# A 32-byte tile behind the small tiles: the start of the later on-chip buffers, modulo 128

**Profiler page.** How to read it: one execution, slowest core, us unless ns; L and a number is a source line. 1 busy time by engine, 2 the same in 40 slices (tenths; PEclk the granted TensorE clock), 3 DMA queues, 4 the chain that set the end, 5 groups by cost and what they waited for, 6 DMA issues and landing times.

```text
span 2581.1 us, 41875 instructions
## 1 busy us (share of the span) xinstructions
PE 2543.9 (99%) x13328; PEld 2188.4 (85%) x13328; DVE 1380.2 (53%) x2073; ACT 1308.9 (51%) x2190; POOL 1016.2 (39%) x749
## 2 busy tenths in 40 slices
PE   8999999999999999999999999999999999999999
PEld 7999998777888888888899999987778888888887
DVE  3114675176556567873241156742766566777732
ACT  4335775275555554334353367743755555533342
POOL 3444221238787760001124443201487787400011
PEclk9999999999999999999999999999999999999999
DMA  4111000223233248431111110003133333573312
GB/s 157 46 49 42 27 2 18 90 66 122 78 110 117 78 156 297 131 106 42 37 44 44 47 36 28 10 18 114 50 106 105 94 106 105 173 276 115 98 49 82
DMA packets 179770, 223.85 MB, mean 87 GB/s; under 512 B 7952, under 2 KB 110736, under 8 KB 179632
## 3 DMA queue, kind: packets, MB, share of 16 engines
q1 hardware_dynamic: 179040, 219.66, 26.8%
q0 software_dynamic: 592, 2.46, 0.3%
HBM read 169.08 MB, written 55.36 MB: 87 GB/s over the span
## 4 chain that ended last, share of the span: by engine, by line
PE 93%; DVE 2%; issue 2%; ACT 1%; POOL 1%; DMA 0%; ACTq 0%; DVEq 0%; SPq 0%; POOLq 0%
PE ps L2045 10%; PE ps L2046 10%; PE ps L2047 10%; PE ps L2409 10%; PE ps L2412 10%; PE ps L2411 10%; PE ps L2433 6%; PE ps L2435 6%; PE ps L2254 6%; PE ps L2434 6%; PE ps L2205 3%; PE ps L2235 3%; PE ps L2180 2%; PE ps L2084 1%; DMA h<-in_x 0%
## 5 line engine op out<-in xcount | busy, mean ns | idle before, releaser
L823 POOL TENSOR_TENSOR w_hl<-w_raw,w_hl 128x1024 fp32r<-128x1024 f32 x84 | 201.6, 2400 | 1025.6 <-ACT w_hl L998 1025.6
L2045 PE MATMUL ps<-w_hl,xT 128*128 128x384 f32 (+1 forms) x1280 | 463.0, 362 | 1.3 <-DVE xT L1524 1.1
L2047 PE MATMUL ps<-w_hl,xT 128*128 128x384 f32 (+1 forms) x1280 | 459.8, 359 | 0.0
L2046 PE MATMUL ps<-w_hl,xT 128*128 128x384 f32 (+1 forms) x1280 | 459.7, 359 | 0.0
L998 ACT ACTIVATE w_hl<-w_raw 128x1024 fp32r<-128x1024 f32 x84 | 89.1, 1061 | 431.6 <-PE ps L2047 403.9
L2045 PEld LDWEIGHTS ps<-w_hl,xT 128*128 128x128 f32 x1280 | 240.1, 188 | 25.8 <-DVE xT L1524 3.2
L2047 PEld LDWEIGHTS ps<-w_hl,xT 128*128 128x128 f32 x1280 | 240.1, 188 | 23.5
L2046 PEld LDWEIGHTS ps<-w_hl,xT 128*128 128x128 f32 x1280 | 240.2, 188 | 22.0
L1541 DVE TENSOR_REDUCE q_sum<-sq 128x384 f32 x80 | 44.2, 553 | 271.9 <-ACT sq L1054 271.9
L1853 DVE SCALAR_TENSOR_TENSOR ps<-c_up,ccols,ps 128x1023 f32<-128x1023 f32 x84 | 107.8, 1283 | 152.4 <-ACT ps L1308 152.4
L1114 ACT ACTIVATE probs<-scores,neg_max 128x192 f32<-128x192 f32 (+5 forms) x256 | 144.3, 565 | 36.2 <-DVE neg_max L1613 35.5
(11 more groups left out here) (271 smaller groups left out, 6272.9 us busy)
## 6 DMA issues: line engine op xcount, KB each, us to landing
ad_raw<-v_rows SPq DMA_DIRECT2D x70, 512.0 KB, 3.7
raw_a<-in_w_up SPq DMA_DIRECT2D x44, 512.0 KB, 5.0
raw_g<-in_w_up SPq DMA_DIRECT2D x44, 512.0 KB, 5.2
v_rows<-c_up SPq DMA_DIRECT2D x22, 1024.0 KB, 4.4
w_raw<-in_w_qkv SPq DMA_DIRECT2D x48, 384.0 KB, 3.2
wd_main<-in_w_down SPq DMA_DIRECT2D x30, 512.0 KB, 7.7
v_rows<-hc_g SPq DMA_DIRECT2D x22, 512.0 KB, 5.0
w_raw<-in_w_o SPq DMA_DIRECT2D x16, 512.0 KB, 3.3
```

The lines of the kernel that those rows point to most:

```text
L823: nc.gpsimd.tensor_tensor(w_hl[:, slot % 2, 1, :], w_raw[:, slot % 2, :], w_hl[:, slot % 2, 0, :].bitcast(F), ALU.subtract) \
L2045: nc.tensor.matmul(dst, lhs[:, k, 0, cols], wh, start=first, stop=False)
L2046: nc.tensor.matmul(dst, lhs[:, k, 0, cols], wl, start=False, stop=False)
L2047: return nc.tensor.matmul(dst, lhs[:, k, 1, cols], wh, start=False, stop=last)
```

**Old kernel.**

- median of 3 executions: 2586.57 us (2586.46 to 2590.55)
- the profiled execution, its own time (span): 2581.1 us
- TensorE matmuls (PE): 2543.9 us busy, 99% of the span, 13328 instructions
- TensorE weight loads (PEld): 2188.4 us busy, 85%
- VectorE (DVE), ScalarE (ACT), GpSimd (POOL): 1380.2, 1308.9, 1016.2 us busy
- DMA: 223.85 MB, mean 87 GB/s
- granted TensorE clock, mean: 1.000

**Computes.**

```python
def reference(x, p, ...):
    h = x                                         # (1, 1024, 1024)
    for i in range(2):
        hn = rmsnorm(h, attn_norm[i])
        aq, ak, av, bq, bk, bv = split(hn @ w_qkv[i])            # 2304 columns
        ya = sliding_window_sink_attention(aq, ak, av, ...)      # 8 heads, 2 key heads, of 64
        yb = chunked_relpos_attention(bq, bk, bv, ...)           # 8 heads of 64
        h = h + concat([ya, yb]) @ w_o[i]
        a, g = split(conv3(rmsnorm(h, ffn_norm[i]) @ w_up[i]))   # 2 x 2816 columns
        h = h + (silu(g) * a) @ w_down[i]
        gate = sigmoid(rmsnorm(h, ple_norm[i]) @ w_ple_gate[i])
        h = h + (p[i] @ w_ple_proj[i]) * gate
    return h
```

**Modification.** One more tile of 8 floats (32 bytes per partition) is declared behind the last of the small tiles. Nothing reads or writes it. Every tile declared behind it starts 32 bytes later.

```diff
         rden = sb("rden", [P, TT])
         warm_in = sb("warm_in", [P, 1])
         warm_out = sb("warm_out", [P, 1])
+        sb("to_line", [P, 8])
```

**After the run.** Run time went down by 1.3%.

| | before | after |
|---|---|---|
| median | 2588.39 us (4 runs, 2586.46 to 2590.55) | 2553.14 us (4 runs, 2553.09 to 2553.27) |
| span of the profiled execution | 2581.1 us | 2551.3 us |
| matmuls (PE) busy | 2543.9 us | 2514.2 us |

The ratio of after to before is 0.9869, with a 95% interval of 0.9856 to 0.9881: 31 to 37 us less. The profiled spans differ by 29.8 us. The kernel before varies by more than the kernel after: over 19 executions in the experiments it took 2584.09 us (2582.6 to 2591.35). So 30 us is what the two traces have to explain. The other 5 lie inside the spread of the kernel before, whose profiled execution was a short one; no trace here shows what lengthens the longer ones.

A forecast was written before the change was run, and what follows sets the result against it. TensorE was taken to bound the kernel nearly everywhere; 6024 mismatched matmuls at about 4 ns give 24 us, 9 of it by analogy, so 2586.6 - 24 gives 2562.6, predicted as 2563 us, range 2553 to 2578.

The forecast's parts named there:

- the sign: Whole kernel: the padding makes it faster, by over 0.2% with chance 0.85.
- the sum: Projections 3840, `bd_two` with `ad` 1176, `x_four` with `ring_four` 1008: 6024 matmuls at about 4 ns, 24 us.
- That TensorE's matmuls set the end: Whole kernel: TensorE is busy 99% of the span, so only shorter or longer matmuls move the end much.
- That matched and mismatched pairs can be told apart in the rows before: 512-column matmuls: 395 to 396 ns with tiles at different addresses modulo 128, 390 to 392 at the same one.
- rival that the matched pairs would rise: Some 3200 matched matmuls rise to 395 ns, nothing falls: 13 us more, 2600 us; chance of slower 0.04.
- other rival: Large products: the 4 ns belongs to the stage or product order, so no change; chance of within 0.2% 0.11.
- About 4 ns for each mismatched matmul: Projections, `bd_two` with `ad`, `x_four` with `ring_four`: each start distance shrinks as much as the duration, about 4 ns.
- 9 us for the 384-column matmuls by analogy: Projections' three lines of 768 matmuls with 384 columns: gain 9 us of the 24, without a matched pair to compare.
- The attention's small matmuls unchanged: Attention: its small matmuls were left unchanged, with no gain counted for them.

**Why the prediction was right, and where its sizes were off.**

**The main cause.** While TensorE streams one tile, it loads weights from another: in the trace the load for the next matmul starts with the stream and takes 0.19 us of its 0.23. Where the two tiles stand at the same address modulo 128, matmuls of 512 columns start 226.7 to 227.1 ns apart; where they stand at 0 and 96, it is 233.1 to 233.4 ns. The padding puts all large tiles at one address, the four kinds of pairs that stood apart (`w_hl` with `xT` and with `pT`, `bd_two` with `ad`, `x_four` with `ring_four`) fall by 6.2 to 6.7 ns a matmul, and the kernel goes from 2588.39 to 2553.14 us. It is the relation that counts: with the 32 bytes placed in front of all large tiles, so that the later ones reach a multiple of 128 but stay apart from the early ones, the kernel took 2585.07 us, as before (ratio 1.0007). With all large tiles at 32 modulo 128 it took 2553.46 us. With only the shared place of `w_hl`, `bd_two` and `ring_four` moved onto the later tiles' address, those pairs fell from 395 or 396 to between 389 and 391 ns, the one pair that this drew apart, `x_two` with `ring_four`, rose from 392 to 396 ns, and the kernel took 2561.1 us (one execution).

**The size and the range.** 2563 us was forecast with a range of 2553 to 2578, and 2553.14 us is its very edge. The mechanism and the sign were right; that the time still fell into the range is luck, as the sum missed terms and had one too many (below).

**That TensorE's matmuls set the end: right.** They are busy 99% of the span, and their busy time fell by 29.7 us as the span fell by 29.8.

**That matched and mismatched pairs can be told apart in the rows before: right, and so was the sign.** The prediction compared the same shape and the same lines with different tiles, 395 to 396 ns against 390 to 392, and called the address the cause. Its rival that the matched pairs would rise when all stand at one address didn't come about: they fell to 389. Its other rival, that the 4 ns belong to the stage or to the order of the products, is excluded by the run that moved the shared place of `w_hl`, `bd_two` and `ring_four`: in the same stage and order of products, the slow pair became fast and a fast one slow.

**About 4 ns for each mismatched matmul: too small.** It is 6.2 to 6.7. The means of the matched pairs, which served as the floor, were no floor: where the pair changed, behind a mismatched pair or behind a matched one at the other address, many groups started their first six or seven matmuls 224 to 236 ns apart and only then settled at 227. So the rows held about 2 ns of the border's cost. For the same reason the matched pairs themselves gained 4.7 us, for which the sum had no term, and the places where pairs change gained 1.5 us. The starts in the timeline before, read over several matmuls, would have shown 227 next to 233. The sum also left out `w_hl` with `pT`, 192 mismatched matmuls that gained 1.3 us.

**9 us for the 384-column matmuls by analogy: wrong, 0.** They start 173.6 ns apart before and after. Their mean duration fell from 336 to 335 ns, in ends that are modelled. Two matmuls with 32 others between them show it in the timelines; before:

```profile
60.17 0.34 PE L2045 MATMUL ps<-w_hl,xT 128*128 128x384 f32 x1
...
65.89 0.33 PE L2045 MATMUL ps<-w_hl,xT 128*128 128x384 f32 x1
```

after:

```profile
60.04 0.33 PE L2046 MATMUL ps<-w_hl,xT 128*128 128x384 f32 x1
...
65.76 0.33 PE L2046 MATMUL ps<-w_hl,xT 128*128 128x384 f32 x1
```

Both are 5.72 us. Why 32 bytes cost 512 columns something and 384 nothing stays open. The 384-column streams also start elsewhere inside `w_hl` (at 0 or 1536 bytes of a slot instead of 0 or 2048), and no run changed that alone.

**The attention's small matmuls unchanged: right.** `v_nat` with `probsT`, together both times, starts 103.6 ns apart before and after, and `ident` with `probs`, which stood apart, 123.4 and 123.2.

Together: 24.2 us from the mismatched 512-column pairs where the sum had 15 (its 24 less the 9 for 384 columns), 6.2 us from terms that it lacked, and 0 for 9. The errors partly cancel: 24 us forecast, 30 in the traces and 35 between the medians. The last 5 lie in the spread of the kernel before (over 19 other executions its median was 2584.09 us).

The Trainium skill, page "TensorE: Matmul & The Clock Gate", section "Part 2: What happens when you issue a matmul", says that TensorE has two independent read ports into the on-chip buffer, so that loading the next weights takes no bandwidth from the running matmul. The runs here show a cost that this does not foresee: with instructions, order and data unchanged, the address of one tile relative to the other costs 6 to 7 ns of 227. That the two reads collide would explain it. It fits that behind `x_two` the distance hangs on where the next weights are loaded from (226.6 or 234.5 ns), but no run here took the weight loads away, so the collision is argued and not shown.

**What to carry to other kernels.**

Where matmuls set the time, look whether the same shape takes different times with different tiles; if it does, list for each pair where the streamed tile and the weights start modulo 128 (or 256, which these runs do not tell apart), and try to make them equal with a few bytes of padding. Do not expect a gain everywhere: here only matmuls with 512 columns gained, while pairs that stood apart with 384 columns (`w_hl` with `xT`) and 128 (`ident` with `probs`) did not. Measure the distance of starts, not the mean duration, and take the floor from deep inside a long group, away from where the pair changes. Where a place is shared by several tiles, moving it mends some pairs and can draw others apart.

**What the runs showed of the hardware that was not expected.**

- A change of address leaves a tail: before, the first matmuls of `x_four` with `ring_three` behind a mismatched group started 224, 231, 235, 229, 232, 231 ns apart, and then at 227. `x_two` with `ring_four` has such a tail behind a matched pair at the other address. The tail's length varies: `x_one` with `ring_three`, also behind a mismatched group, had one distance of 231 and then 227. Why is open.
- Kernels with mismatched pairs vary more from one execution to the next: the kernel before by 8.8 us (19 executions), with all tiles shifted by 32 bytes by 7.5 (10), with 64 bytes between the groups by 5.4 (10), against 0.2 and 0.8 us for the two kernels without them (4 each). That the cost of a mismatch itself varies would explain it; no second trace shows it.
- 64 bytes apart is not the same both ways: 233.3 ns with the stream at 0 and the weights at 64, 229.9 ns with the stream at 64 and the weights at 0, both with 512 columns. The tiles and stages differ too, so which of these makes the difference is open.
- With the stream at 0, weights at 64 cost the 384-column matmuls 1.6 ns (173.6 to 175.2), and weights at 96 cost them nothing.
